# Layer norm statistics by partition quarters, finer waits at stage edges, and inverses a step later in a hybrid streaming encoder layer

**Profile.** The page is one execution under the profiler, slowest core; times in us unless marked ns, Lnnn a source line. Parts: engine busy times, 40 slices in busy tenths (PEclk is TensorE's granted clock), DMA queues, the critical chain, the costliest instruction groups (busy, mean ns, idle before and its releaser), DMA issues.

```text
span 1367.7 us, 27541 instructions; the slowest of 8 cores (1355.7 to 1367.7 us)
## 1 busy us (share of the span) xinstructions
PE 1284.6 (94%) x9680; PEld 725.3 (53%) x9680; DVE 592.4 (43%) x1610; ACT 532.2 (39%) x1430; POOL 322.5 (24%) x435
## 2 busy tenths in 40 slices
PE   1799999999999899999999999999999989999997
PEld 1465554555654565565445655555655446666443
DVE  0356676385226322223473477646721722222125
ACT  2545666454116411113352377645511631111012
POOL 1103454210336100001221255432033510000121
PEclk9999999999999999999999999999999999999999
DMA  9916555578651533864528354457334063344223
GB/s 172 226 35 136 109 108 101 105 182 154 124 93 32 93 62 66 155 149 102 133 107 164 72 123 94 99 118 201 63 67 80 10 119 68 64 78 92 49 57 125
DMA packets 36259, 143.07 MB, mean 105 GB/s; under 512 B 7385, under 2 KB 9433, under 8 KB 26389
## 3 DMA queue, kind: packets, MB, share of 16 engines
q0 software_dynamic: 12432, 83.65, 35.0%
q1 hardware_dynamic: 23693, 57.67, 15.2%
HBM read 193.56 MB, written 11.40 MB: 150 GB/s over the span
## 4 chain that ended last, share of the span: by engine, by line
PE 79%; DMA 6%; ACT 5%; DVE 4%; issue 4%; POOL 1%; SPq 1%; DVEq 0%; POOLq 0%; ACTq 0%
PE psum_all L754 24%; PE psum_all L699 17%; PE psum_all L772 11%; PE psum_all L617 6%; DMA wsl<-wg 6%; PE psum_all L482 5%; PE psum_all L636 4%; PE psum_all L723 2%; PE psum_all L567 2%; ACT arena L901 2%; DVE hT L1160 1%; PE psum_all L583 1%; DVE arena L1268 1%; ACT arena L812 1%; POOL arena L1658 1%
## 5 line engine op out<-in xcount | busy, mean ns | idle before, releaser
L754 PE MATMUL psum_all<-hT,wsl 128*128 128x384 bf16 x2112 | 346.8, 327 | 9.7 <-DMA wsl<-wg 5.8
L754 PEld LDWEIGHTS psum_all<-hT,wsl 128*128 128x128 bf16 x2112 | 206.5, 98 | 148.4 <-issue 13.9
L1486 DVE TENSOR_TENSOR arena<-psum_all,arena 128x384 bf16<-128x384 f32 x132 | 73.5, 558 | 265.6 <-PE psum_all L754 259.8
L772 PE MATMUL psum_all<-wsl,arena 128*128 128x512 bf16 x792 | 172.9, 379 | 0.0
L1042 ACT ACTIVATE arena<-psum_all 128x384 bf16<-128x384 f32 x132 | 64.7, 492 | 267.5 <-PE psum_all L754 263.6
L1606 POOL TENSOR_TENSOR arena<-arena 128x384 bf16<-128x384 f32 (+2 forms) x152 | 125.9, 849 | 141.1 <-DVE arena L1275 141.1
L901 ACT ACTIVATE arena<-arena 128x193 f32<-128x193 f32 x288 | 127.6, 445 | 78.0 <-DVE arena L1268 77.8
L299 POOL DMA_DIRECT2D wsl<-wg x68 | 37.4, 551 | 504.8 <-PE psum_all L754 245.6
L699 PE MATMUL psum_all<-hT,wsl 128*128 128x384 bf16 x768 | 141.2, 327 | 4.1 <-DMA wsl<-wg 2.0
L617 PE MATMUL psum_all<-hT,wsl 128*128 128x416 bf16 (+2 forms) x768 | 142.8, 331 | 0.1
L699 PE MATMUL psum_all<-arena,wsl 128*128 128x384 bf16 x768 | 141.5, 327 | 0.0
(11 more groups left out here) (119 smaller groups left out, 1312.2 us busy)
## 6 DMA issues: line engine op xcount, KB each, us to landing
wsl<-wg POOLq DMA_DIRECT2D x68, 1024.0 KB, 10.4
arena<-xp SPq DMA_DIRECT2D x34, 512.0 KB, 11.1
wsl<-wd POOLq DMA_DIRECT2D x8, 1408.0 KB, 10.3
yp<-arena SPq DMA_DIRECT2D x16, 512.0 KB, 2.7
arena<-arena SPq DMA_DIRECT2D x64, 78.2 KB, 2.1
arena<-arena SPq DMA_DIRECT2D x64, 78.2 KB, 2.1
arena<-arena SPq DMA_DIRECT2D x64, 78.1 KB, 3.3
arena<-arena SPq DMA_DIRECT2D x64, 78.1 KB, 3.2
```

What stands on the lines that cost most here:

```text
L754: m = nc.tensor.matmul(ps[:, 0:384], lhsT=v[:, kc, c0:c0 + 128], rhs=self.hT[:, kc, n0:n1], start=(kc == 0), stop=(kc == 7))
L772: m = nc.tensor.matmul(bank[t][:, :], lhsT=self.actT[:, 11 * kh + kc, 128 * t:128 * t + 128], rhs=v[:, kc, :], start=(kh == 0 and kc == 0) ...
L1486: i = nc.vector.tensor_tensor(out=self.actT[:, 2 * gi + fc, n0:n1], in0=self.bank(key)[:, 0:384], in1=self.sgs[turn % 2], op=ALU.mult)
```

**Old kernel.**

| what | value |
| --- | --- |
| time, median of 3 runs | 1373.5 us (1372.56 to 1374.44) |
| profiled execution, its own time | 1369.22 us |
| its span on the slowest core | 1367.7 us (cores: 1355.7 to 1367.7 us) |
| mean granted TensorE clock, by core | 0.992 to 0.998 |
| TensorE matmul busy (PE) | 1284.6 us (94%) |
| VectorE, ScalarE, GpSimd busy | 592.4, 532.2, 322.5 us |
| end of the last matmul in the span | 1358.1 us |
| DMA | 143.07 MB, mean 105 GB/s |

**Computes.**

```python
h = _rmsnorm(x, norm1_g) * (1 + sc1) + sh1
proj = h @ w_in                      # q, k, v, glu_in, gates
y_a = att @ w_attn_out               # attention over 128 earlier frames and the own chunk

# _conv_module
z = a * jax.nn.sigmoid(g)
y = lax.conv_general_dilated(zp, dw_w, ...) + dw_b      # depthwise, width 31
mu = jnp.mean(y, axis=-1, keepdims=True)                # _layernorm over 1024 channels
var = jnp.mean(jnp.square(y - mu), axis=-1, keepdims=True)
y = (y - mu) * lax.rsqrt(var + EPS) * ln_g + ln_b
y = y * jax.nn.sigmoid(y)
y_b = y @ w_conv_out

x = x + gt1 * ((g_a * y_a + g_b * y_b) @ w_out)
h2 = _rmsnorm(x, norm2_g) * (1 + sc2) + sh2
gate, up = jnp.split(h2 @ w_ffn_up, 2, axis=-1)
x = x + gt2 * ((jax.nn.silu(gate) * up) @ w_ffn_down)
y = _rmsnorm(x, final_g)
```

**Modification.** The statistics become two steps. First, the sums and sums of squares of four channel chunks at a time are taken with a 128x32 matrix of ones, each chunk into its own 32 partitions of a bank (two rounds, over chunks 0 to 3 and 4 to 7); the six banks are copied to the SBUF as 32-bit numbers, and one 32-bit matmul for each, with a 128x128 matrix of 1/32, adds the four quarters. The rounds are separated by blocks of the gated stage, and the squares of chunks 0 to 3 are taken before them. Besides: the first GLU pieces of the attention stage go ahead of its first scores and of its waits; the convolution of chunk 5 goes ahead of the last GLU blocks; VectorE inverts the softmax sums of a step after the minimum of the next; the output projection waits for the gated branches by thirds of the tokens; six banks instead of five take its products and two instead of three its transposes; the loads that follow it are issued earlier; and the last tile of the second slice is finished by halves of its columns, with the last addition on VectorE in place of GpSimd and the final product shared by VectorE and ScalarE, and stored in two parts.

```diff
-        self.onesb = sb("onesb", [128, 128], BF16)
+        self.onesb = sb("onesb", [128, 32], BF16)
+        self.quarters = sb("quarters", [128, 128], F32)
...
-        self.ysq = [[cut(110696 + 2304 * i + 768 * k, [384], BF16) for k in range(3)] for i in range(2)]
+        self.ysq = [[cut(36864 + 2304 * i + 768 * k, [384], BF16) for k in range(3)] for i in range(4)]
+        self.parts = [cut(27648 + 1536 * k, [384], F32) for k in range(6)]
...
@@ pieces_between @@
+            if c == 7:
+                order += y(5)
...
@@ pe_attention_and_conv @@
-        for e in ("act", "dve"):
-            pe.wait_ge(self.sig(e + "_proj"), ("end", s))
-        pe.wait_ge(self.sig("dve_pro"), "hm")
-        pe.wait_ge(self.sig("d_Vc"), (s, 1))
         for n in range(ns + 3):
+            if n == 0:
+
+                for piece in pieces[0]:
+                    self.pe_piece(s, *piece)
+                for e in ("act", "dve"):
+                    pe.wait_ge(self.sig(e + "_proj"), ("end", s))
+                pe.wait_ge(self.sig("dve_pro"), "hm")
+                pe.wait_ge(self.sig("d_Vc"), (s, 1))
             if n < ns:
                 scores(n)
-            for piece in pieces[2 * n]:
+            for piece in pieces[2 * n] if n else []:
                 self.pe_piece(s, *piece)
...
-    def pe_conv_stats(self, s):
+    def pe_stat_quarters(self, s, half):
...
+        for bi, (n0, n1) in enumerate(NB):
+            if half == 0:
+                sums = self.claim(2 + bi, ("psum", s, bi), self.sig("act_ln"))
+                squares = self.claim(5 + bi, ("psqs", s, bi), self.sig("dve_ln"))
+            else:
+                sums, squares = self.banks[2 + bi], self.banks[5 + bi]
+            pe.wait_ge(self.sig("act_conv"), ("u", s, 4 * half + 3))
+            pe.wait_ge(self.sig(by[bi]), (s, 4 * half + 3))
+            for g, c in chunks:
+                nc.tensor.matmul(sums[32 * g:32 * g + 32, 0:384], lhsT=self.onesb[:, :], rhs=self.uT[:, c, n0:n1], start=(half == 0),
+                                 stop=(half == 1), tile_position=(0, 32 * g))
+            for g, c in chunks:
+                m = nc.tensor.matmul(squares[32 * g:32 * g + 32, 0:384], lhsT=self.onesb[:, :], rhs=self.ysq[g][bi], start=(half == 0),
+                                     stop=(half == 1), tile_position=(0, 32 * g))
+            m.then_inc(done.sem, done.count(("quarters", s, half, bi)))
+
+    def pe_stat_totals(self, s):
...
+        for bi in range(3):
+            for k, what, by in ((bi, "sum", "act_ln"), (3 + bi, "sqs", "dve_ln")):
+                pe.wait_ge(self.sig(by), ("p" + what, s, bi))
+                ps = self.claim(2 + k, (what, s, bi), self.sig(by))
+                m = nc.tensor.matmul(ps[:, 0:384], lhsT=self.quarters[:, :], rhs=self.parts[k], start=True, stop=True)
+            m.then_inc(done.sem, done.count(("totals", s, bi)))

     def gated_sequence(self, s):
...
-        order = [("a", 0, bi) for bi in range(3)] + [("y", 7, bi) for bi in range(3)] + [("stats", 0, 0)]
+        order = [("squares", 0, 0)] + [("a", 0, bi) for bi in range(3)] + [("a", 1, 0)] + [("y", 7, bi) for bi in range(3)]
+        order += [("quarters", 0, 0), ("squares", 1, 0), ("a", 1, 1), ("quarters", 1, 0), ("parts", 0, 0), ("a", 1, 2), ("totals", 0, 0)]
...
@@ pe_gated_block @@
+        held = (which, c) == ("a", 1) and bi > 0
...
-            ps = self.claim(self.ring(0, 8), key, self.sig(by))
+            ps = self.claim(self.ring(0, 2 if held else 8), key, self.sig(by))
...
@@ pe_out_and_norm2 @@
-        pe.wait_ge(self.sig("pool_gate"), (s, 7, 2))
...
-            ps = self.claim(self.ring(5, 3), ("ht", s, t), self.sig(other(t) + "_out")).bitcast(BF16)
+            ps = self.claim(self.ring(6, 2), ("ht", s, t), self.sig(other(t) + "_out")).bitcast(BF16)
...
+        for t, gi in self.out_order():
+            v = self.weight(s, f"wo{gi}")
+            key = ("wo", s, gi, t)
+            pe.wait_ge(self.sig("pool_gate"), (s, 7, t // 3))
+            ps = self.claim(self.ring(0, 6), key, self.sig("dve_out"))
...
@@ act_mix, dve_mix @@
-                    for k in self.ln_after(3 * c + i - 4):
+                    for k in self.ln_after(3 * c + i - 6):
...
+    def act_parts(self, s):
+        ln = self.sig("act_ln")
+        for bi in range(3):
+            self.act.wait_ge(self.sig("pe_stat"), ("quarters", s, 1, bi))
+            self.act_copy(self.parts[bi], self.bank(("psum", s, bi))[:, 0:384], ln, ("psum", s, bi))
...
@@ dve_attention_and_conv @@
             if n < ns:
                 minimum(n)
+            if 1 <= n <= ns:
+                inverse(n - 1)
             if 2 <= n < ns + 2:
                 evacuate(n - 2)
-            if n < ns:
-                inverse(n)
...
@@ dve_ffn_down @@
+        def last_half():
+
+            k = self.stat_slot(3, 1, 8)
+            x = self.X1[:, 8, 512:1024]
+            dve.wait_ge(done, ("dn", 1, 1, 8))
+            i = nc.vector.tensor_tensor(out=x, in0=x, in1=self.tmpg[1], op=ALU.add)
...
+            gained(1)
+            dve.wait_ge(self.sig("act_final"), ("rt", 1, 8))
+            i = nc.vector.reciprocal(out=self.stat[:, 2, k:k + 1], in_=self.stat[:, 1, k:k + 1])
...
+            x = self.xsl[0][:, 0:512]
+            i = nc.vector.tensor_scalar(out=x, in0=x, scalar1=self.stat[:, 2, k:k + 1], scalar2=None, op0=ALU.mult)
...
@@ pool_squares @@
-        pool.wait_ge(self.sig("z_stored"), s)
+        pool.wait_ge(self.sig("pe_attn"), ("pt", s, len(self.attention_steps()) - 1))
...
-            if c >= 2:
-                pool.wait_ge(self.sig("pe_stat"), (s, c - 2, 2))
+            if c >= 4:
+                pool.wait_ge(self.sig("pe_stat"), ("quarters", s, 0, 2))
...
@@ pool_out @@
+        for t, gi in self.out_order():
+            if t == 8:
+                self.load_after(s, f"wo{gi}")
...
-        for gi in range(2):
-            self.load_after(s, f"wo{gi}")
```

More of the change, by code:

```diff
@@ L362, in pieces_between @@
         order = []
+        y = lambda c: [(("y", c, bi), 8 * (512, 512, 160)[bi]) for bi in range(3)]
         for c in range(8):
+            if c == 7:
+                order += y(5)
             for bi in range(3):
@@ L368, in pieces_between @@
                 order += [(("z", c - 1, 0), 512)]
-            if c >= 2:
-                order += [(("y", c - 2, bi), 8 * (512, 512, 160)[bi]) for bi in range(3)]
-        order += [(("z", 7, 0), 512)] + [(("y", 6, bi), 8 * (512, 512, 160)[bi]) for bi in range(3)]
+            if 2 <= c < 7:
+                order += y(c - 2)
+        order += [(("z", 7, 0), 512)] + y(6)
         halves = 2 * (len(self.attention_steps()) + 3)
@@ L379, in pieces_between, with out_order @@
         return out
+    def out_order(self):
+        return [(t, gi) for t in range(9) for gi in range(2)]
     def up_order(self):
@@ L638, in pe_piece @@
             m.then_inc(done.sem, done.count(("y", s, c, i)))
-    def pe_conv_stats(self, s):
+    def pe_stat_quarters(self, s, half):
         nc, pe = self.nc, self.pe
         done = self.sig("pe_stat")
-        sums = [self.claim((4, 5, 6)[bi], ("sum", s, bi), self.sig("act_ln")) for bi in range(3)]
-        squares = [self.claim((7, 0, 1)[bi], ("sqs", s, bi), self.sig("dve_ln")) for bi in range(3)]
         by = ("act_sq", "dve_sq", "pool_sq")
[L647 to L653, removed]
+        chunks = [(g, 4 * half + g) for g in range(4)]
+        for bi, (n0, n1) in enumerate(NB):
[13 more added lines that the diff above has]
+            m.then_inc(done.sem, done.count(("quarters", s, half, bi)))
@@ L675, in pe_gated @@
                 self.pe_piece(s, kind, c, i)
-            elif kind == "stats":
-                self.pe_conv_stats(s)
+            elif kind == "quarters":
+                self.pe_stat_quarters(s, c)
+            elif kind == "totals":
+                self.pe_stat_totals(s)
+            elif kind in ("squares", "parts"):
+                pass
             elif kind == "row":
@@ L715, in transposes @@
             m.then_inc(done.sem, done.count(("ht", s, t)))
-        for t in range(9):
-            for gi in range(2):
[L719 to L727, removed]
+        for t, gi in self.out_order():
[3 more added lines that the diff above has]
+            ps = self.claim(self.ring(0, 6), key, self.sig("dve_out"))
+            for kc in range(8):
+                m = nc.tensor.matmul(ps[:, :], lhsT=self.M[:, kc, 128 * t:128 * t + 128], rhs=v[:, kc, :], start=(kc == 0), stop=(kc == 7))
+            m.then_inc(done.sem, done.count(key))
+            if t == 8:
+                self.slot_used(s, f"wo{gi}", done, key)
+            if (t >= 2 and gi == 1):
                 transposes(t - 2)
-        self.pe_up_block(s, 0, 5)
-        self.pe_up_block(s, 1, 5)
+        self.pe_up_block(s, 0, 6)
+        self.pe_up_block(s, 1, 6)
         transposes(7)
-        self.pe_up_block(s, 2, 5)
-        self.pe_up_block(s, 3, 5)
+        self.pe_up_block(s, 2, 6)
+        self.pe_up_block(s, 3, 6)
```

(113 more changed lines are left out.)

32 lines of the change are left out of this document (27 added, 5 removed).

**Forecast.** TensorE, with matmuls busy 94% of the span, was taken to bound the kernel, so edges count almost in full. 19.5 + 4.1 + 2 + 2 + 2 - 4, about 25 us gained, gave 1348 us, range 1340 to 1360.

**Outcome.** Run time went down by 1.4%.

The changed kernel takes 1352.73 us (median; 1351.4 to 1353.54) against 1373.97 us before on the same chip: a ratio of 0.9856 (95% interval 0.9843 to 0.9869). The profiled execution took 1352.03 us with a span of 1350.5 us.

A forecast was written before the change was run, and what follows sets the result against it.

The forecast's parts named there:

- sum of about 25 us: Whole kernel: the gain forecast, 19.5 + 4.1 + 2 + 2 + 2 - 4 us.
- largest term: Layer norm statistics: replacing the old block, priced at 15.6 + 15.5 us over both slices, gains about 19.5 us net.
- The two prices of the new parts: New statistics: about 4.5 us for 96 matmuls of 32 output partitions, about 7 us for the 12 32-bit totals.
- took off 1 to 2 us: Between statistics rounds: the second round waits for GpSimd's squares and the totals for six copies, 1 to 2 us a slice.
- The output projection's wait: Start of output projection: the 4.1 us wait for the last gated block over two slices goes; first tiles need one third.
- took 4 us off: Given back: waits of the second statistics round and totals, and some earlier starts ending in weight loads; 4 us together.
- The inverse of the softmax sums a step later: Attention: of the 4.2 us that scores waited for VectorE's minimum, 2 us are gained.
- The way to slower that was named: Attention: late inverse delays GpSimd's normalisation, 0.5 us wait in 72 steps; with doubled totals about 1391 us; slower, chance 0.04.
- The last tile, finished by halves: Kernel end: half-row addition moves to VectorE, full-row square becomes half, last product is halved; about 2 us gained.
- The early GLU pieces: Start of attention: GLU pieces placed earlier give about 2 us more.

**Why the prediction had the outcome right and its main term wrong.**

The forecast was 1348 us (1340 to 1360); measured were 1352.7 us against 1374.0 us before, a ratio of 0.9856 (0.9843 to 0.9869). The direction and the rough size held, but the sum of about 25 us was not made of what was measured. That it came close was luck: its largest term was some 15 us too large, and parts that it had too small, not at all or with the wrong sign gave about as much.

**The main cause of the gain is the end of waits of TensorE at the edges of stages, most of all around the output projection.** With the two weight loads behind it issued late again the kernel took 1360.9 us (ratio to before 0.9931), with its wait for the last gated block put back 1359.5 us (0.9906), with the statistics and their place in the order put back, and the banks as they are after the change, 1359.7 us (0.9919). These are 8, 7 and 7 us. They add up to somewhat more than the gain of 21 us, as each run has its own slowest core. On the mean of the eight cores they are 5.0, 4.4 and 5.4 us, together 14.8 us, where the whole change gave the mean core 14.8 us in the profiled pair and 16.4 us over the timed executions. The rest is that the slowest core lies 3.5 us above the mean, before some 6 us, and what one session differs from another.

**The statistics were to give 19.5 us; that term failed.** It took 15.6 + 15.5 us as the time of 96 matmuls and in the same sentence 0.162 us for each, which makes 15.6 us in all. The two groups interleave: each matmul is 0.32 us long and starts 0.16 us behind the other group's, so their busy times lie over each other, and the old block took 8.1 us a slice, 0.3 of it a wait. The new parts take 12 x 0.16 us for the quarters and 3.87 us for the totals, 5.8 us a slice, and 7.0 us with their waits. So TensorE's own work fell by about 4 us in both slices, a fifth of the term. The two prices of the new parts were nearly right: 4.5 us forecast for the quarters and 3.9 measured, 7 forecast for the totals and 7.7 measured. A 32-bit matmul of 384 columns took 0.645 us, four times the 0.162 us of a bf16 one; the Trainium skill ("FP8 and Floating Point Precision", TensorE Precision Notes) says that a true FP32 matmul takes four passes through the array, and the trace agrees.

**What the new order gave beside that was not in the sum.** In the kernel before, the last convolution piece waited 0.8 to 2.2 us in slice 0 on every core, for its shifted rows or VectorE; one more gated block ahead of it covers this (at most 0.3 us after). Waits of 0.6 and 0.3 us at the head of the old block in slice 0, and of 0.9 us behind it, went too. Against them stand waits of 0.2 and 0.4 us a slice between the rounds, where the forecast took off 1 to 2 us, and one for the layer norm, begun two blocks later, of 0.7 and 1.5 us.

**The output projection's wait was to give 4.1 us; it gave more.** The mechanism held. With the wait alone put back the kernel took 6.8 us more, and 4.4 us more on the mean core. What the term left out is the clock: behind an idle 2.05 us the granted clock was 0.91 over 18 us on some cores, and the output stage took 37.0 us in place of 35.3. Where the rest of the 6.8 us comes from is not shown.

**The loads were forecast with the wrong sign.** The forecast took 4 us off, partly since earlier starts would end in waits for weights. The change itself issues the two loads behind the output projection 6.2 and 1.6 us earlier, and the waits of TensorE for weights in the up stages, 0.7 to 4.1 us before in 15 of the 16, are gone. The late loads alone cost 8.2 us. The change lists the earlier loads, but the sum has no term for what they end. The line for it was in the waits of the kernel before (core 7: total us, times, longest):

```profile
PE psum_all L754 <- DMA wsl<-wg: 5.8, 2, 3.9
```

**The inverse of the softmax sums a step later was to give 2 us, by shorter waits of the scores; it gave nothing clear of noise.** With it put back the kernel took 1353.2 us against 1352.7. The scores' wait for VectorE did fall from 4.2 to 2.1 us, but 2.4 us of waits of the transposes for GpSimd came in its place. It shortens attention by 2.0 us in slice 0 and lengthens it in slice 1 by 1.1 us: there the first transposes wait 1.5 us for GpSimd, and the granted clock is 0.89 in the first 15.6 us of the stage on every core, and 1.00 with the inverse put back. The way to slower that was named (0.5 us of wait in each of 72 steps) did not come: the transposes waited once in each slice.

**The last tile, finished by halves, was to give 2 us at the end; it gave none.** From the last matmul to the end of the span it is 9.6 us in both traces. The work after the last matmul is 0.6 us shorter, as VectorE is still in tile 7's product for 0.9 us when the last matmul ends, and the end of the span comes 4.7 us after the start of the two half stores, against 3.9 us for the one whole.

**The early GLU pieces were to give about 2 us; the traces show almost none of it left.** From the start of the last transposes of the projection stage to the first matmul of attention it is 2.0 us before and 1.0 after in each slice. But with the inverse put back, so that this part stays, attention takes 1.2 and 0.7 us longer than before, counted from that first matmul. The scores in it wait 0.3 us (slice 0) and 0.8 us (slice 1) more for VectorE, and the 32-bit transposes behind the last GLU pieces (L638) wait 0.8 us in each slice, where they did not before. The convolution of chunk 5 was moved in the same place. No run tests either by itself, so their shares are not shown.

**What to carry to other kernels.**

Where two groups of instructions interleave on one engine, their busy times may lie over each other: price them by the distance of their starts, or by the length of the block, not by the sum. Price a wait of a busy TensorE with what follows it: here waits of 2 to 5 us cost 1.5 to 1.8 times their length where the clock fell behind them (2.05 us and 1.7 behind it; 3.27 us in a stage 5.8 us longer; 5.07 us in one 7.4 us longer). A shorter edge is a gain only if the next wait behind it does not grow. When a diff moves the issue of a transfer by a few microseconds, look whether anything waits for that transfer in the trace of before; and when it changes how often a ring of buffers is drawn, look which buffer the next stage draws. Where each part has its own slowest core, compare the mean core as well: there the parts add up.

**What the runs showed of the hardware that was not expected.**

- The granted clock fell behind waits as short as 2.05 us: 0.91 over the next 18.15 us, 1.7 us lost. It did so on some cores only, in 8 of the 32 output stages with this wait and in none of the 96 without it. Behind 3.27 us it was 0.82 over 16 us, and behind 5.07 us 0.90 over 16.5 us.
- At the start of attention in slice 1 the clock fell (0.89, on all eight cores) behind waits of TensorE of 0.9, 1.1 and 1.5 us, at 4.3, 9.3 and 11.1 us into the stage. It stayed at 1.00 on all eight cores with the inverse put back, where the waits are 0.9, 1.1 and 1.2 us at 4.3, 9.3 and 13.2 us. The waits alone do not settle it: in five kernels with the later inverse and other parts put back the clock fell there on 26 of 40 cores.
- Four matmuls with 32 outputs each and 384 columns, to four quarters of a bank's partitions, ran in 0.16 us together, the time of one with 128 outputs; the forecast, from the convolution's 47 ns each, had 0.19 us.
